# One Trainium2 kernel, eight cores: gate rows and own-token products moved later in a window of weight units, and a third pair of PSUM banks

### Which function is being tuned?

```python
h = rmsnorm(h_res, norm1_g[l])
proj = h @ w_in[l]
(fq, fk, fv, f_logit, gq, gk, gv, b_logit, a_logit, gz, gate_logit) = jnp.split(proj, IN_SPLIT, axis=-1)
fq = rmsnorm(fq...); fk = rmsnorm(fk...)
log_f = jax.nn.log_sigmoid(f_logit + fox_f_bias[l])
y_a = fox_attention(fq, fk, fv, log_f) @ w_branch_a[l]
qkv = jax.nn.silu(causal_dwconv(jnp.concatenate([gq, gk, gv], axis=-1), gdn_conv_w[l]))   # 4 taps
gq, gk = l2norm(gq) * GDN_HEAD_DIM ** -0.5, l2norm(gk)
beta = jax.nn.sigmoid(b_logit)
g = -jnp.exp(gdn_a_log[l]) * jax.nn.softplus(a_logit + gdn_dt_bias[l])
o_b = gated_delta_rule(gq, gk, gv, beta, g)
...
h_res = h_res + mixed @ w_out[l]
h_res = h_res + (silu(conv(h @ w_up)_gate) * conv(h @ w_up)_val) @ w_down
```

### What does the change do?

The schedule of the first 13 units is changed and unit 2 gets a PSUM pair of its own:

- `row_pick` is added up on GpSimd after the low part of unit 2, and the `rows` product stands after the first quarter of unit 2 (before: second quarter of unit 1). The other gate steps (selects, gates, log_gates, scan, gate_rows, f_rows, gate_exps, gate_lows) stand where the new `early` table puts them.
- The first tanh of unit 0, its square and the first two key sums stand later; a tanh of one column is issued right after the square roots on ScalarE. The input of the own tokens is computed ahead of `stat_in` on VectorE.
- Unit 0 uses PSUM pair 1, unit 1 pair 0, unit 2 pair 2 (banks 4 and 5), and from unit 3 on the parity of the unit decides. So unit 3 waits for unit 0, unit 4 for unit 1, and from unit 5 on each for the unit two before it.
- Own tokens start at unit 4, four units in a row at units 4, 6 and 8 (before: three in a row at 2, 4, 6 and 8), three in a row behind that.
- The four `q_conv` taps and what follows them are issued only in every second quarter: taps at quarters 8.2, 9.0, 9.2 and 10.0 (unit.quarter, counted from 0), before at 8.1, 8.2, 8.3 and 9.0. `q_norm` moves from 12.0 to 12.1 and `fq_norm` from 12.2 to 12.3.

```diff
--- before.py
+++ after.py
@@ -60,7 +60,9 @@
 IDLE = 6
 SMALL_TILE = 32
 SMALL_BATCH = P // SMALL_TILE
-FIRST_OWN = 2
+FIRST_OWN = 4
+UNIT_PAIR = [1, 0, 2] + [u % 2 for u in range(3, 24)]
+PAIR_BEFORE = {u: u - (3 if u < 5 else 2) for u in range(3, 24)}
 OWN_IN_A_ROW = 3
 
 G_HALF = HL + OWN // 2 + NT // 2
@@ -136,7 +138,7 @@
 
     steps = [("split", 0), ("split", 1), ("first", 0)]
     own = [("own", i) for i in range(len(OWN_UNITS))]
-    side = [("tok", 0)] + HEAD_STEPS + [("q_norm", 0), ("pause", 0), ("fq_norm", 0), ("pause", 0)]
+    side = [("tok", 0)] + HEAD_STEPS + [("pause", 0), ("q_norm", 0), ("pause", 0), ("fq_norm", 0)]
     keys = [("pause", 0)] + [("fk_sum", b) for b in range(0, FOX_BLOCKS, 2)] + [("fk_root", 0), ("aqk", 0), ("fk_split", 0)]
     keys += [("fk_norm", b) for b in range(FOX_BLOCKS)]
 
@@ -152,8 +154,8 @@
         if steps[-1] in (("mats", HH - 1), ("mats", HEADS - 1)):
             steps.append(("send", steps[-1][1] // HH))
 
-    early = {(1, 1): ("rows", 0), (2, 2): ("selects", 0), (2, 3): ("gates", 0), (3, 1): ("log_gates", 0), (3, 3): ("scan", 0), (4, 1): ("scan", 1), (4, 3): ("scan", 2),
-             (5, 1): ("gate_rows", 0), (5, 3): ("f_rows", 0), (6, 1): ("gate_exps", 0), (6, 3): ("gate_lows", 0)}
+    early = {(2, 0): ("rows", 0), (2, 2): ("selects", 0), (3, 0): ("gates", 0), (3, 2): ("log_gates", 0), (4, 0): ("scan", 0), (4, 2): ("scan", 1), (5, 0): ("scan", 2),
+             (5, 2): ("gate_rows", 0), (6, 0): ("f_rows", 0), (6, 2): ("gate_exps", 0), (7, 0): ("gate_lows", 0)}
 
     later = []
 
@@ -175,21 +177,25 @@
                 steps.append(("scale", u - 1))
                 if u + 1 < len(KV):
                     steps.append(("split", u + 1))
+                if u == 2:
+                    steps.append(("silu", 0))
                 steps.append(("take", u - 1))
+                if u == 2:
+                    steps.append(("k_sq", 0))
             if FIRST_OWN <= u < len(KV) and q == 1 and u % 2 == FIRST_OWN % 2:
-                for _ in range(min(OWN_IN_A_ROW, len(own) - OWN_LEFT)):
+                for _ in range(min(OWN_IN_A_ROW + (u < FIRST_OWN + 6), len(own) - OWN_LEFT)):
                     own_step()
-            if q == 1 and 2 <= u < HEADS + 2:
-                steps.append(("k_sum", u - 2))
+            if (q == 1 and 4 <= u < HEADS + 2) or (u == 3 and q in (1, 3)):
+                steps.append(("k_sum", u - 2 - (u == 3 and q == 1)))
             if q == 1 and FIRST_FV + 1 <= u <= FIRST_V:
                 steps.append(("turn_v", u - 1 - FIRST_FV))
-            if q == 2 and u - 1 in GDN_OF:
+            if q == 2 and u > 1 and u - 1 in GDN_OF:
                 steps.append(("silu", GDN_OF[u - 1]))
-            if q == 3 and 1 <= u < HEADS + 1:
+            if q == 3 and 2 <= u < HEADS + 1:
                 steps.append(("k_sq", u - 1))
             if (u, q) in early:
                 steps.append(early[u, q])
-            if later:
+            if later and q % 2 == 0:
                 steps.append(later.pop(0))
                 if steps[-1][0] == "q_silu":
                     steps.append(("q_sq", 0))
@@ -202,7 +208,7 @@
                 if u + 1 in VECTOR_LOWS:
                     steps.append(("low", u + 1))
                 if u == 1:
-                    steps += [("stat_in", 0), ("own_input", 0)]
+                    steps += [("own_input", 0), ("stat_in", 0)]
             if (u, q) in LOAD_AT:
                 steps.append(("load", LOAD_AT.index((u, q))))
             if (u, q) == MASK_AT:
@@ -644,7 +650,7 @@
                     slot = PLACE[("kv", u)][0]
                     nc.gpsimd.tensor_tensor(w_lo[:, u % 2, :], ring[:, slot, :], w_hi[:, u % 2, :].bitcast(F32),
                                             ALU.subtract).then_inc(sem("w_lo"), 1)
-                if u == 1:
+                if u == 2:
                     pool.wait_ge(sem("w_lo"), LOW_NO[u])
                     pool.wait_ge(sem("tables_loaded"), 32)
                     for i in range(SMALL_BATCH):
@@ -736,7 +742,7 @@
                 pe.wait_ge(sem("w_lo"), 1)
                 for step in range(KD):
                     pe.wait_ge(sem("n1_lo"), step + 1)
-                    mm = split_products(wide_pair(0), UNIT_PARTS, 0, step, step == 0, step == KD - 1, HALO)
+                    mm = split_products(wide_pair(UNIT_PAIR[0]), UNIT_PARTS, 0, step, step == 0, step == KD - 1, HALO)
                     if step == SMALL_BATCH - 1:
                         pe.wait_ge(sem("small_gained"), 2)
                         small_products(0)
@@ -772,10 +778,12 @@
             def kv(u, part):
                 if part == 0:
                     wait_low_part(pe, u)
-                    if u >= 2:
-                        wait_taken(pe, u - 2)
+                    if u == 2:
+                        pe.wait_ge(sem("n1_rooted"), 2)
+                    if u in PAIR_BEFORE:
+                        wait_taken(pe, PAIR_BEFORE[u])
                 for k in range(part * KD // 4, (part + 1) * KD // 4):
-                    out, halo = (wide_pair(u % 2), HALO) if u in GDN_OF else (pair(u % 2), 0)
+                    out, halo = (wide_pair(UNIT_PAIR[u]), HALO) if u in GDN_OF else (pair(UNIT_PAIR[u]), 0)
                     mm = split_products(out, UNIT_PARTS, u % 2, k, k == 0, k == KD - 1, halo)
                 if part == 3:
                     mm.then_inc(sem("kv_done"), 1)
@@ -793,6 +801,7 @@
                     pe.wait_ge(sem("own_taken"), group - 1)
                 if i == 0:
                     pe.wait_ge(sem("h_own"), 2)
+                    wait_taken(pe, 2)
                 wait_loaded(pe, ("own", i))
                 wide = OWN_UNITS[i][0] == "gq"
                 w = Q_IN if wide else OWN
@@ -1224,6 +1233,7 @@
                     act.wait_ge(sem("n1_sum"), half + 1)
                     nc.scalar.activation(factors[:, half, :], wide_pair(2)[:, half, :], ACT.Sqrt,
                                          bias=param("eps"), scale=1.0 / D).then_inc(sem("n1_rooted"), 1)
+                nc.scalar.activation(a_coef[:, 1:2], ones[0:R_END, 0:1], ACT.Tanh)
                 act.dma_start(unseen, mask[OWN - 1:OWN, :].broadcast_to([R_GRP, L])).then_inc(sem("unseen"), 16)
                 act.wait_ge(SIDE_READY, SIDE_NO[("first", 0)] + 1)
                 nc.scalar.copy(halves(small_sums[:]), pair(SIDE)).then_inc(SIDE_FREE, 1)
@@ -1265,7 +1275,7 @@
                     act.wait_ge(sem("vector_start"), 2)
                 if b >= 2:
                     act.wait_ge(sem("woven"), b - 1)
-                nc.scalar.activation(halves(conv_out[:, b % 2, :]), wide_pair(u % 2)[:, :, HALO:], ACT.Copy,
+                nc.scalar.activation(halves(conv_out[:, b % 2, :]), wide_pair(UNIT_PAIR[u])[:, :, HALO:], ACT.Copy,
                                      scale=param("gdn_taps", b * GDN_TAPS + GDN_TAPS - 1)).then_inc(sem("first_tap"), 1)
 
             def silu(b):
@@ -1652,10 +1662,10 @@
                 dve.wait_ge(sem("kv_done"), u + 1)
                 what, j = KV[u]
                 if u in GDN_OF:
-                    out, factor = wide_pair(u % 2), factors[:]
+                    out, factor = wide_pair(UNIT_PAIR[u]), factors[:]
                     there = out
                 else:
-                    out, factor = pair(u % 2), factors[:, :, HALO:]
+                    out, factor = pair(UNIT_PAIR[u]), factors[:, :, HALO:]
                     there = halves(fk[:, j, :] if what == "fk" else fv_in[:, j % 2, :])
                     if what == "fk" and j == 0:
                         dve.wait_ge(sem("selects"), 1)
@@ -1671,7 +1681,7 @@
                 for i in range(1, GDN_TAPS):
                     at = GDN_TAPS - 1 - i
                     tap = param("gdn_taps", b * GDN_TAPS + at)
-                    src = wide_pair(u % 2)[:, :, HALO - i:HALO - i + HL]
+                    src = wide_pair(UNIT_PAIR[u])[:, :, HALO - i:HALO - i + HL]
                     if i > 1:
                         dve.wait_ge(sem("conv"), b * (GDN_TAPS - 1) + i - 1)
                     nc.vector.scalar_tensor_tensor(halves(conv_out[:, b % 2, :]), src, tap,
```

### Where does the old version spend its time?

One profiled execution on the slowest core, in us unless ns is written; L12 is line 12 of the kernel. 1 busy time (PEld: TensorE's weight loads), 2 busy tenths in 40 slices (PEclk: granted clock), 3 DMA queues, 4 the chain that ended last, 5 costly groups with the idle time before them and its releaser, 6 DMA issues.

```text
span 432.8 us, 12812 instructions; the slowest of 8 cores (428.1 to 432.8 us)
## 1 busy us (share of the span) xinstructions
PE 403.4 (93%) x5646; PEld 370.9 (86%) x5646; DVE 257.7 (60%) x489; ACT 141.2 (33%) x248; POOL 136.5 (32%) x168
## 2 busy tenths in 40 slices
PE   3869999988799999999999889999999999999996
PEld 2659999988799999999999777899998899887773
DVE  4965488868357546644777788589942024333342
ACT  3825743554244733023331477711120020000000
POOL 5242224322022889889885740100000000000000
PEclk9999999999699999999999999999999999999999
DMA  7961633605146162554364460199559999999940
GB/s 197 336 193 50 226 119 145 244 2 195 48 83 210 27 242 78 197 217 154 143 240 139 96 224 2 58 326 327 219 175 327 317 342 340 323 336 312 340 168 24
DMA packets 32516, 83.74 MB, mean 193 GB/s; under 512 B 12445, under 2 KB 12445, under 8 KB 32461
## 3 DMA queue, kind: packets, MB, share of 16 engines
q1 hardware_dynamic: 25952, 79.83, 54.1%
q10 hardware_dynamic: 5965, 1.23, 1.6%
q0 software_dynamic: 544, 1.87, 1.5%
HBM read 81.56 MB, written 1.36 MB: 192 GB/s over the span
## 4 chain that ended last, share of the span: by engine, by line
PE 78%; DVE 9%; DMA 4%; issue 4%; ACT 2%; ACTq 1%; SPq 1%; POOL 0%; DVEq 0%
PE ps L710 26%; PE ps L1150 13%; PE ps L786 7%; PE ps L1092 6%; PE ps L1163 4%; DMA x_in<-in_x_t 3%; PE ps L1018 2%; PE ps L1045 2%; PE ps L1058 2%; PE ps L1029 2%; PE ps L806 2%; PE ps L868 2%; DMA sel_raw<-in_selects 1%; DVE conv_out L1677 1%; DVE q L1740 1%
## 5 line engine op out<-in xcount | busy, mean ns | idle before, releaser
L710 PE MATMUL ps<-h_hi,w_hi 128*128 128x268 f32 (+1 forms) x384 | 84.0, 301 | 2.7 <-DVE h_lo L1527 2.2
L710 PE MATMUL ps<-h_lo,w_hi 128*128 128x268 f32 (+1 forms) x384 | 79.6, 289 | 0.0
L710 PE MATMUL ps<-h_hi,w_lo 128*128 128x268 f32 (+1 forms) x384 | 79.6, 289 | 0.0
L710 PEld LDWEIGHTS ps<-h_hi,w_hi 128*128 128x128 f32 x384 | 61.4, 193 | 6.0 <-issue 2.5
L645 POOL TENSOR_TENSOR w_lo<-ring,w_hi 128x1024 fp32r<-128x1024 f32 x17 | 42.0, 2473 | 72.2 <-ACT w_hi L1193 71.9
L710 PEld LDWEIGHTS ps<-h_lo,w_hi 128*128 128x128 f32 x384 | 61.1, 192 | 0.0
L710 PEld LDWEIGHTS ps<-h_hi,w_lo 128*128 128x128 f32 x384 | 61.0, 192 | 0.0
L1677 DVE SCALAR_TENSOR_TENSOR conv_out<-ps,prm,conv_out 128x528 f32<-128x528 f32 x48 | 36.8, 767 | 16.5 <-ACT conv_out L1268 15.4
L786 PE MATMUL ps<-h_own,ring 128*64 128x66 f32 (+1 forms) x1152 | 36.8, 223 | 0.0
L786 PEld LDWEIGHTS ps<-h_own,ring 128*64 128x64 f32 x1152 | 35.0, 137 | 1.8
L1193 ACT CAST w_hi<-ring 128x1024 fp32r<-128x1024 f32 x24 | 25.0, 1042 | 33.5 <-PE ps L710 25.5
(11 more groups left out here) (309 smaller groups left out, 748.4 us busy)
## 6 DMA issues: line engine op xcount, KB each, us to landing
ring<-in_w_units SPq DMA_DIRECT2D x76, 512.0 KB, 6.5
late<-in_w_units SPq DMA_DIRECT2D x16, 1024.0 KB, 22.9
merge_mem<-in_w_units SPq DMA_DIRECT2D x6, 1024.0 KB, 23.3
score_mem<-in_w_units SPq DMA_DIRECT2D x4, 1024.0 KB, 15.2
m_mem<-in_w_units SPq DMA_DIRECT2D x4, 1024.0 KB, 19.5
v_mem<-in_w_units SPq DMA_DIRECT2D x2, 1536.0 KB, 23.0
x_in<-in_x_t SPq DMA_DIRECT2D x4, 528.0 KB, 10.2
key_mem<-in_w_units SPq DMA_DIRECT2D x2, 1024.0 KB, 17.9
```

Of the source, the lines that this page charges most:

```text
L710: mm = nc.tensor.matmul(out[:, half, :], a(s, k), x[:, k, HALO - halo + half * HL:HALO + (half + 1) * HL], start=start and n == 0, stop=st ...
```

### What were the times without the change?

| what | value |
| --- | --- |
| time, median of 3 runs | 436.89 us |
| time of the profiled execution | 434.67 us |
| its span on the slowest core, and over the 8 cores | 432.8 us, 428.1 to 432.8 us |
| PE busy | 403.4 us (93%) |
| DVE busy | 257.7 us (60%) |
| ACT busy | 141.2 us (33%) |
| POOL busy | 136.5 us (32%) |
| mean granted clock of the 8 cores | 0.983 to 0.996 |

### What was expected?

TensorE was taken to set the pace in the window, with the change acting where it stops. The terms 3.2 + 2.5 + 2.5 - 1.5 = 6.7 us took 436.9 to about 430.5 us, range 427.0 to 435.5 us.

### What happened to the run time?

New time over old: 1.0055, so slower.

The changed kernel takes 440.28 us (median of 20 runs, 438.37 to 450.73) against 437.9 us of the kernel before (20 runs, 435.56 to 439.75). The ratio is 1.0055 with a 95% interval of 1.0039 to 1.0072: slower by about 2.4 us, where 430.5 us had been forecast. The profiled execution took 440.01 us; its spans are 431.6 to 438.2 us over the cores, against 428.1 to 432.8 us before.

What follows compares the result with a forecast made beforehand.

Steps and rivals of the forecast that it cites:

- Start: At the window's start, the picker's product's 2.2 us wait and a later unit's 1.0 us wait both go: 3.2 us.
- Last key sum: At about 105 us, two query taps move behind the last key sum, removing about 2.5 of its 3.0 us wait.
- Clock: The 5 us after 110 us at 1.2 GHz, costing 2.5 us of work, stay away without the long stop before.
- Low gate parts ahead of the token rows: In unit 7, low gate parts on VectorE directly ahead of the token rows cost 1.5 us in longer TensorE stops.
- The strongest way to end slower: TensorE arrives earlier, VectorE does not: side-bank stops from unit 7, +3.0 and +2.5 us, about 439.2 us; slower 0.09.

### Why was the prediction wrong?

The forecast was 430.5 us, 6.7 us faster; measured was 440.28 us against 437.9, 0.55% slower. The main cause: the change puts VectorE steps that read only SBUF right where GpSimd computes the low weight part, and they stand still until it ends. Six instructions take 2.05 to 2.92 us in place of 0.2 to 0.74 us; before, one did. Up to unit 10, VectorE's busy time for the same work grows from 76.8 to 85.8 us, and all of that is lengthening of single instructions. With GpSimd's instruction cut into four, and nothing else, the changed kernel took 435.9 us, 1.1% less; the same cut in the kernel before gave 0.4%. The difference of 0.7%, uncertain by about 0.5%, covers the loss.

- Start, 3.2 us expected (the picker's product no longer waits for GpSimd, 2.2 us, and a unit no longer for the convolution in its banks, 1.0 us). The picker's wait went (2.2 us on the core that was read, 3.0 us on average over the eight), and unit 4 was finished 1.6 to 5.5 us earlier, about 2 us of which only because two own-token units were still to come. But the own-token input met GpSimd (2.80 us in place of 0.74), which delayed VectorE, and 1.9 us were lost when the second key sum waited for the first to be read out; with GpSimd in pieces that wait was 0.5 us. In unit 6, 2.0 us more were lost on core 1 to the taps of unit 4, behind two scan steps of 2.06 and 2.39 us (shortest form 0.6 to 0.7). By the end of unit 8 the gain had become a loss of 2.4 us on average.
- Last key sum, 2.5 of 3.0 us expected from moving two query taps behind it. It still waited 2.4 us. The 2.82 us of query tap in the chain was read as the price of query convolution. It was one instruction of 0.7 us that stood 2.2 us behind GpSimd. The tap now in that place met GpSimd too (2.76 us). Two taps were taken away, one collision was kept. With GpSimd in pieces this wait was 1.8 us with the old schedule and 0.8 us with the new one, so all that the change did here, the moved taps among it, is worth about 1.0 us.
- Clock, 2.5 us expected back. The changed kernel had more low clock and not less: 10.2 us at 1.2 GHz per core in the first 160 us, 6.4 before. With pieces and gate steps behind the taps together it was 0.4 us, so the low clock can go with the stops; but it doesn't follow their sum, as the kernel before with pieces had fewer stops than without (9.4 us, 9.8) and more low clock (8.5 us, 6.4).
- Low gate parts ahead of the token rows, 1.5 us against. Core 1 lost 0.9 us at the token rows, 1.4 us ahead of the first head (2.1, 0.7 before) and 0.6 us for taps, and gained 1.5 us at the products of keys (1.9 to 0.4 us): about 1.4 us in all. The size came out as forecast partly by luck, since part of it was a collision that nobody had priced (token rows 2.05 us in place of 0.2 to 0.5; with GpSimd in pieces the wait ahead of the first head was back at 0.7 us on average).

The steps that failed are "both waits should go: 3.2 us" and "most of the 3.0 us should go, say 2.5 us", and with them the clock. Each took a VectorE instruction's time as fixed wherever it is put. What the runs show in their place is an instruction time that depends on what GpSimd does at that moment: 0.7 us alone, up to 2.92 us beside it. (The forecast's own sum, 436.9 - 6.7, gives 430.2 and not 430.5 us, which changes nothing.) The strongest way to end slower was named rightly in kind (short stops from VectorE, more low clock) and given a chance of 0.09; nothing in it asked why a 0.7 us instruction had a row of 2.8 us.

A gain near the one that was forecast can be had from most of the change, with one thing added that the forecast didn't have. With the gate steps behind the convolution taps and GpSimd in pieces, the rest of the change as it is, the kernel took 431.5 us, 0.9887 of the kernel before; 0.4% of that the pieces gave the kernel before as well.

What stays open: whether the gate steps ahead of the taps would cost anything if nothing stood still. With the gate steps behind the taps and GpSimd whole the kernel took 437.64 us, 1.0007 of the kernel before, and that edit takes collisions away and changes the order at once. In the changed kernel GpSimd also starts the triangular systems later (their load took 6.5 us from issue to use on core 1, 4.2 before), and unit 13 then waits up to 2.3 us for its low part. Whether this follows from the new order or from the loads beside it wasn't tried. Nor were the third pair and the own tokens tried alone.

### What carries over to other kernels?

Before VectorE steps are moved, mark where GpSimd is busy. Steps that read two operands from SBUF, and `tensor_scalar` and copies within SBUF, belong outside those spans; steps with an operand in PSUM can go into them (0.70 us beside GpSimd, as alone). A row much longer than its likes (2.82 us among 0.70 us) may be a collision and not a cost: look whether it ends just behind a GpSimd instruction. If it does, taking steps away around it can leave the next one to stand still in its place. Issuing the long GpSimd instruction in pieces helped beside a loaded VectorE: four of 256 columns took 2.8 to 4.0 us in all where one took 2.4, and still gained 0.4% and 1.1%. It does not take the collisions away (9.8 us of lengthening up to unit 10 in place of 14.0), so placing the steps and cutting the instruction add up (6.1 us).

### What did the runs show of the hardware?

- The blocking goes by instruction. Against one GpSimd subtraction of 1024 columns a VectorE instruction of 0.7 us took up to 2.92 us; against pieces of 256 columns 1.1 to 1.3 us, and more of its neighbours were touched.
- It hits small instructions just as hard: a `tensor_scalar` of 88x48 with one SBUF input took 2.05 us, and 0.21 us in the run where it met nothing. That agrees with the two-port modes of the Trainium skill's page "SBUF — State Buffer", section "Who interferes with whom".
- The low clock also came behind shorter stops: on core 1 of the changed kernel it fell at 86 us, after stops of 2.0, 0.5 and 0.9 us that began at 65, 78 and 83 us, where core 7 of the kernel before had kept full clock until 109 us, the end of its stop of 3.0 us. The sum of the stops does not foretell it: per core, 12.1 us of stops went with 10.2 us at 1.2 GHz, 9.9 with 9.4, 9.8 with 6.4, 9.4 with 8.5, 8.7 with 3.8 and 7.5 with 0.4.
